# Eight-core decoder layer: gate and pool projections by batches of 32 tokens, a kept pool half, and the second batch's merge behind the first output product

### What is the reference?

```python
proj = jnp.einsum("btd,de->bte", h, w_in[l])
xr, gate_r = proj[..., :D_RNN], proj[..., D_RNN:2 * D_RNN]
xp, g_logits = proj[..., 2 * D_RNN:2 * D_RNN + D_POOL], proj[..., 2 * D_RNN + D_POOL:]
...
# rglru_branch: conv, then r = sigmoid(xb @ w_rg + b_rg), i = sigmoid(xb @ w_ig + b_ig)
log_a = LRU_C * r * jax.nn.log_sigmoid(lru_L)
a = jnp.exp(log_a)
mult = jnp.sqrt(-jnp.expm1(2.0 * log_a))
_, h = lax.associative_scan(_lru_combine, (a, mult * i * xc), axis=1)
return h * jax.nn.gelu(gate)
...
y_a = jnp.einsum("bte,ed->btd", rglru_branch(...), w_proj_a[l])
y_b = jnp.einsum("bte,ed->btd", pool_branch(...), w_proj_b[l])
gates = jax.nn.sigmoid(g_logits)
merged = gates[..., :D_MODEL] * y_a + gates[..., D_MODEL:] * y_b
mix_out = jnp.einsum("btd,de->bte", merged, w_out[l])
h = layer_norm(ALPHA * h + mix_out, ln1_g[l], ln1_b[l])
ids, wts = peer_retrieve(hf, w_q[l], sub_keys[l])       # 8 heads, top 16 of 128 x 128 keys
ffn = peer_experts(hf, ids, wts, expert_u[l], expert_v[l])   # gathers 128 expert rows a token
h = layer_norm(ALPHA * h + ffn, ln2_g[l], ln2_b[l])
```

### What was edited?

- Gate logits and the pool product take two batches of 32 tokens by four groups of 256 columns (eight products of 32 x 256 a tile for two of 64 x 512), so their results lie as the output product's do; the recurrent projection likewise, each batch in its own bank, with the second batch of the last two chunks behind the first batch.
- ScalarE takes the decays of chunks 4 to 7 between the gates' tanhs, VectorE squares them ahead of the multipliers (chunks 6 and 7 into other buffers), and the tanhs of the logits change their order.
- VectorE takes the gated pool product in two halves (between recurrences 5 and 6, and behind 7); its transposes are copied to SBUF by ScalarE, and VectorE adds them to the recurrent half's transposes in one instruction a batch.
- Of the second batch the transposes, the sum, the input residual and most of the output product come behind the first batch's output product, and the masks behind the first batch's normalisation. ScalarE takes a square root of a constant ahead of the first deviation.

Declarations of semaphores are left out of the diff.

```diff
--- before.py
+++ after.py
@@ -101,7 +101,8 @@
 DIAGS = 4
-OUT_ORDER = (0, 1, 4, 5, 2, 3, 6, 7)
+OUT_ORDER = tuple(range(8))
+YA_LATE = 2
 def logits(fill):
@@ -126,6 +127,7 @@
 RNN = [("x", 0), ("x", 1), ("x", 2), ("x", 3), ("g", 0), ("x", 4), ("x", 5), ("g", 1), ("x", 6), ("x", 7),
        ("g", 2), ("g", 3)]
 SQUARED = (4, 5, 6, 7)
+SQUARE_CHUNK = {6: 3, 7: 1}
 RNN_AT = {name: m for m, name in enumerate(RNN)}
...
@@ -335,8 +338,8 @@
         X_BANK, RI_BANK = (0, 1), (2, 3, 4)
         TR_BANK = ((6, 7), (2, 3), (4, 5), (2, 3), (4, 5))
         GR_BANK, GELT_BANK, GLA_BANK, GLB_BANK = 7, (7, 5), 6, 7
-        XP_BANK, POOLT_BANK, MIXT_BANK, YB_BANK, YA_BANK, O_BANK = 5, 5, 5, 5, 4, (3, 2)
-        MGT_BANK, PST_BANK, H1T_BANK = (0, 1), (4, 6, 4, 4), ((0, 1), (0, 1))
+        XP_BANK, POOLT_BANK, MIXT_BANK, YB_BANK, YA_BANK, O_BANK = 5, 5, 5, 5, (4, 1), (3, 2)
+        MGT_BANK, PMGT_BANK, PST_BANK, H1T_BANK = (0, 6), 7, (4, 6, 4, 4), ((0, 1), (0, 1))
         Q_BANK, QT_BANK, S_BANK, F_BANK = (5, 5, 3, 3), (3, 3, 2, 2), (6, 4, 6, 0), (5, 3)
         COLS_BANK, LN_BANK, DUP_BANK, WARM_BANK = 7, 7, ((0, 1), (1, 7)), 2
         QUARTERS = HD // 2
@@ -482,9 +485,24 @@
             def own_rows(k):
                 return ht32[:, k, PW - OWN:PW]
+            def batch_tile(kind, k, b, out, stationary, start, stop):
+
+                tile = ring[:, ring_slot((kind, k)), :]
+                for g in range(GROUPS):
+                    last = mm(out[g * BATCH:(g + 1) * BATCH, :], stationary[:, b * BATCH:(b + 1) * BATCH],
+                              tile[:, g * GC:(g + 1) * GC], start=start, stop=stop)
+                return last
+
+            def batches_product(kind, k, bank, stationary, total):
+                pe.wait_ge(*ring_full((kind, k)))
+                for b in range(2):
+                    last = batch_tile(kind, k, b, ps[:, bank, b * GC:(b + 1) * GC], stationary,
+                                      k == 0 and b == 0, k == total - 1 and b == 1)
+                last.then_inc(used, 1)
+
             def logits_of(fill):
                 for kind, k in logits(fill):
-                    own_product(kind, range(k, k + 1), GLA_BANK if kind == "gla" else GLB_BANK, own_rows, C)
+                    batches_product(kind, k, GLA_BANK if kind == "gla" else GLB_BANK, own_rows(k), C)
             def row_transposes(t):
                 pe.wait_ge(h_ready, t + 1)
@@ -624,40 +642,48 @@
             gates_of(3)
             logits_of(5)
             pe.wait_ge(mixt_ready, POOL_GROUPS)
-            own_product("yb", range(POOL_GROUPS), YB_BANK, lambda g: mixt[:, g, :], POOL_GROUPS)
-
-            pe.wait_ge(alpha_ready, 1)
-            pe.wait_ge(ri_evac, 4 * C)
-            for b in range(2):
+            for g in range(POOL_GROUPS):
+                batches_product("yb", g, YB_BANK, mixt[:, g, :], POOL_GROUPS)
+
+            def input_residual(b):
                 for k in QUERY_ORDER:
                     mm(ps[k // 2 * BATCH:(k // 2 + 1) * BATCH, O_BANK[b], k % 2 * P:(k % 2 + 1) * P],
                        own_rows(k)[:, b * BATCH:(b + 1) * BATCH], alpha_ident[:, :], start=k % 2 == 0, stop=False)
-            def merged_out(j):
-                return ps[:, MGT_BANK[j // 2], j % 2 * P:(j % 2 + 1) * P]
-
-            for c in range(C):
+            def ya_tile(c, b):
+                pe.wait_ge(*ring_full(("ya", c)))
+                return batch_tile("ya", c, b, ps[:, YA_BANK[b], 0:GC], yat[:, c, :], c == 0, c == C - 1)
+
+            def half_transposed(bank, source, b):
+
+                for j in range(2):
+                    at = b * GC + j * P
+                    last = nc.tensor.transpose(ps[:, bank, at:at + P], source[:, at:at + P], ident[:, :])
+                return last
+
+            pe.wait_ge(alpha_ready, 1)
+            pe.wait_ge(ri_evac, 4 * C)
+            input_residual(0)
+            for c in range(C - YA_LATE):
                 pe.wait_ge(ya_ready, c + 1)
-                own_product("ya", range(c, c + 1), YA_BANK, lambda k: yat[:, k, :], C)
+                ya_tile(c, 0)
+                ya_tile(c, 1).then_inc(used, 1)
             pe.wait_ge(thb_ready, 1)
-            for j in range(HD // P):
-                mm(merged_out(j), thb[:, j * P:(j + 1) * P], ident[:, :], start=j % 2 == 0, stop=False)
-            for b in range(2):
-                pe.wait_ge(mrg_ready, b + 1)
-                for j in (2 * b, 2 * b + 1):
-                    last = mm(merged_out(j), tha[:, j * P:(j + 1) * P], ident[:, :], start=False, stop=j % 2 == 1)
-                last.then_inc(mgt_done, 1)
-
-            def chunk_of(t):
-
-                def rows(k):
-                    at = (k % 4) * P + (k // 4) * OWN
-                    return t[:, at:at + OWN]
-                return rows
-
-            pe.wait_ge(mgt_act, 1)
+            half_transposed(PMGT_BANK, thb, 0).then_inc(pool_done, 1)
+            for c in range(C - YA_LATE, C):
+                pe.wait_ge(ya_ready, c + 1)
+                last = ya_tile(c, 0)
+            last.then_inc(ya_done, 1)
+            ya_tile(C - 2, 1).then_inc(used, 1)
+            pe.wait_ge(mrg_ready, 1)
+            half_transposed(MGT_BANK[0], tha, 0).then_inc(mgt_done, 1)
+            ya_tile(C - 1, 1).then_inc(used, 1)
+
+            def merged_rows(b, k):
+                at = b * GC + k % 2 * P + k // 2 * BATCH
+                return mgt[:, at:at + BATCH]
+
             pe.wait_ge(wo_in, 16 * C)
-            merged_rows = chunk_of(mgt)
             def grouped(bank, stationary, moving, start, stop):
@@ -667,11 +693,9 @@
                 return last
             def output_product(b, ks):
+                pe.wait_ge(mgt_ready, b + 1)
                 for k in ks:
-                    if b == 0 and k == 2:
-                        pe.wait_ge(mgt_dve, 1)
-                    last = grouped(O_BANK[b], merged_rows(k)[:, b * BATCH:(b + 1) * BATCH], wo[:, k, :], False,
-                                   k == OUT_ORDER[-1])
+                    last = grouped(O_BANK[b], merged_rows(b, k), wo[:, k, :], False, k == OUT_ORDER[-1])
                 return last
             def collected(n):
@@ -738,17 +762,21 @@
                         j % BATCH_SLOTS == BATCH_SLOTS - 1).then_inc(v_used, 1)
             output_product(0, OUT_ORDER).then_inc(o_done, 1)
-            output_product(1, OUT_ORDER[0:1])
-            pe.wait_ge(mask_ready, GROUPS + 1)
+            pe.wait_ge(thb_ready, 2)
+            pe.wait_ge(pool_kept, 1)
+            half_transposed(PMGT_BANK, thb, 1).then_inc(pool_done, 1)
+            pe.wait_ge(mrg_ready, 2)
+            half_transposed(MGT_BANK[1], tha, 1).then_inc(mgt_done, 1)
+            pe.wait_ge(same_ready, 1)
             collected(0)
-            output_product(1, OUT_ORDER[1:4])
+            input_residual(1)
             normal_transposes(0)
             query_product(0, 0)
-            output_product(1, OUT_ORDER[4:5])
+            output_product(1, OUT_ORDER[0:1])
             query_transposes(0)
-            output_product(1, OUT_ORDER[5:6])
+            output_product(1, OUT_ORDER[1:2])
             scores(0)
-            output_product(1, OUT_ORDER[6:8]).then_inc(o_done, 1)
+            output_product(1, OUT_ORDER[2:8]).then_inc(o_done, 1)
             pe.wait_ge(ln_in, 16 * GROUPS)
             pe.wait_ge(pick_ready, GROUPS)
             norm_rows(0)
@@ -756,6 +784,7 @@
             query_transposes(1)
             scores(1)
             pe.wait_ge(h1_ready, 1)
+            pe.wait_ge(mask_ready, GROUPS)
             duplicated(0)
             residual(0)
             pe.wait_ge(ce_ready, 1)
@@ -886,14 +915,14 @@
                     act.wait_ge(ri_done, 8 * ((c - 4) // 2) + 8)
                 S_.activation(xc_hi[:, c % 4, :], X[:, c, :], ACT.Copy).then_inc(xc_hi_done, 1)
-            def gates_out(n, outputs=range(4)):
+            def gates_out(n, outputs=range(4), halves=range(2)):
                 if n >= 2:
                     act.wait_ge(mm_done, 2 * n - 2)
                     act.wait_ge(gi_done, 2 * n - 2)
                 for o in outputs:
-                    for half in range(2):
+                    for half in halves:
                         u = 8 * n + 2 * o + half
                         act.wait_ge(ri_done, u + 1)
                         b = (o // 2) * C + 2 * n + o % 2
@@ -999,28 +1028,41 @@
             x_out(7, 0)
             xc_high(6)
             x_out(7, 1)
+            gates_out(2, (0,))
             weight_high(11)
-            gates_out(2, range(3))
+            gates_out(2, (1,))
+            decayed(4)
+            gates_out(2, (2,), (0,))
             xc_high(7)
+            gates_out(2, (2,), (1,))
+            decay_tanh(4)
             gates_out(2, (3,))
-            decay(4)
             decay(5)
-            gates_out(3, (0, 1))
+            gates_out(3, (0,))
             decayed(6)
-            gates_out(3, (2,))
+            gates_out(3, (1,))
+            decayed(7)
+            gates_out(3, (2,), (0,))
```

(95 more changed lines are left out.)

### What does the profiler show before the change?

The page is one execution under the profiler, slowest core; times in us unless marked ns, Lnnn a source line. Parts: engine busy times, 40 slices in busy tenths (PEclk is TensorE's granted clock), DMA queues, the critical chain, the costliest instruction groups (busy, mean ns, idle before and its releaser), DMA issues.

```text
span 361.3 us, 5404 instructions; the slowest of 8 cores (358.9 to 361.3 us)
## 1 busy us (share of the span) xinstructions
PE 237.5 (66%) x2014; PEld 144.5 (40%) x2014; DVE 244.7 (68%) x613; ACT 129.8 (36%) x275; POOL 88.4 (24%) x95
## 2 busy tenths in 40 slices
PE   5999999999999999864346635165342153333574
PEld 4766799897898445440012111022010010000242
DVE  2689979598587972659895445986367974444454
ACT  3697536868859911135120100311031210000002
POOL 0000000000040500352326523147243083352500
PEclk9999999999999999966558586568555555555589
DMA  7999999995979999499999999999999999999991
GB/s 182 312 322 324 317 336 330 320 327 195 284 237 303 318 343 345 153 278 316 336 346 335 343 336 336 335 336 335 331 337 324 341 328 346 339 336 345 307 346 53
DMA packets 22490, 111.21 MB, mean 308 GB/s; under 512 B 3088, under 2 KB 3504, under 8 KB 14400
## 3 DMA queue, kind: packets, MB, share of 16 engines
q0 software_dynamic: 10928, 72.37, 59.7%
q1 hardware_dynamic: 11296, 38.37, 33.1%
q10 hardware_dynamic: 240, 0.13, 0.1%
HBM read 110.61 MB, written 0.26 MB: 307 GB/s over the span
## 4 chain that ended last, share of the span: by engine, by line
DMA 37%; PE 30%; DVE 19%; issue 7%; POOL 3%; ACT 3%; DVEq 0%; POOLq 0%
DMA uv<-uv_d,idx 31%; PE ps L465 6%; PE ps L665 5%; PE ps L467 5%; PE ps L466 5%; DMA uv<-uv_d,last_idx 4%; PE ps L472 4%; POOL uv L449 3%; DVE M L1257 2%; DMA htown<-xs_d 1%; PE ps L518 1%; DVE ht_lo L1130 1%; DVE h L1138 1%; PE ps L501 1%; PE ps L602 1%
## 5 line engine op out<-in xcount | busy, mean ns | idle before, releaser
L665 PE MATMUL ps<-uv,diag 128*32 128x256 f32 x512 | 61.2, 566 | 107.9 <-DVE diag L1492 107.7
L1485 DVE CUSTOM_DVE_ANT_0 junk<-h1dup,uv 128x1024 f32<-128x1024 f32 x64 | 78.5, 1226 | 65.1 <-DMA uv<-uv_d,idx 60.7
L449 POOL DMA_INDIRECT uv<-uv_d,idx x62 | 74.2, 1196 | 133.2 <-PE ps L665 100.5
L665 PEld LDWEIGHTS ps<-uv,diag 128*32 128x32 f32 x512 | 12.6, 132 | 149.7 <-DVE diag L1492 147.7
L1071 ACT ACTIVATE gz<-z 128x1 f32<-128x1 f32 x64 | 12.6, 202 | 131.2 <-DVE z L1485 130.9
L465 PE MATMUL ps<-ht_hi,whi 128*128 128x256 f32 (+1 forms) x128 | 37.1, 290 | 0.9 <-DVE ht_lo L1130 0.9
L467 PE MATMUL ps<-ht_hi,wlo 128*128 128x256 f32 (+1 forms) x128 | 36.5, 285 | 0.0
L466 PE MATMUL ps<-ht_lo,whi 128*128 128x256 f32 (+1 forms) x128 | 36.3, 284 | 0.0
L420 POOL DMA_DIRECT2D wo<-wo_d x8 | 4.4, 578 | 104.3 <-PE ps L467 104.3
L465 PEld LDWEIGHTS ps<-ht_hi,whi 128*128 128x128 f32 x128 | 24.1, 188 | 5.1 <-DVE ht_lo L1130 2.7
L466 PEld LDWEIGHTS ps<-ht_lo,whi 128*128 128x128 f32 x128 | 24.1, 188 | 0.0
(11 more groups left out here) (198 smaller groups left out, 403.7 us busy)
## 6 DMA issues: line engine op xcount, KB each, us to landing
ring<-wgl_d SPq DMA_DIRECT2D x16, 512.0 KB, 17.8
ring<-wq_d SPq DMA_DIRECT2D x16, 512.0 KB, 14.8
ring<-wrnn_d SPq DMA_DIRECT2D x12, 512.0 KB, 17.8
ring<-wgr_d SPq DMA_DIRECT2D x8, 512.0 KB, 15.2
ring<-wpa_d SPq DMA_DIRECT2D x8, 512.0 KB, 7.4
wo<-wo_d POOLq DMA_DIRECT2D x8, 512.0 KB, 11.9
ring<-wxp_d SPq DMA_DIRECT2D x4, 512.0 KB, 15.7
ring<-wpb_d SPq DMA_DIRECT2D x4, 512.0 KB, 15.8
```

The lines of the kernel that those rows point to most:

```text
L449: G.indirect_dma_start(uv[j % BUFS][:, :], None, uv_d, bass.IndirectOffsetOnAxis(ap=idx[:, j:j + 1], axis=0))\
L665: last = mm(ps[g * BATCH:(g + 1) * BATCH, bank, 0:GC], stationary, moving[:, g * GC:(g + 1) * GC], start=start, stop=stop)
L1485: V.tensor_tensor_reduce(junk[:, :], h1dup[:, j // BATCH_SLOTS, :], uv[j % BUFS][:, 0:D], 1.0, 0.0, ALU.mult, ALU.add, z[:, j:j + 1]).then ...
```

### How long did it take before?

| | before |
|---|---|
| time, median of 3 | 366.04 us (365.39 to 366.88) |
| the profiled execution | 363.44 us, span of its slowest core 361.3 us |
| span of the other cores | 358.9 to 359.8 us |
| mean granted TensorE clock of the cores | 0.763 to 0.776 |
| busy | PE 66%, DVE 68%, ACT 36%, POOL 24% |
| chain that ended last | DMA 37%, PE 30%, DVE 19%, issue 7%, POOL 3%, ACT 3% |

### What happened to the run time?

The edit cost 0.71% of the run time.

| | before | after |
|---|---|---|
| time, median of ten runs each | 365.56 us (364.12 to 366.88) | 368.03 us (367.12 to 369.42) |
| ratio, 95% interval | | 1.0071 (1.0048 to 1.0093) |
| the profiled execution | 363.44 us | 367.12 us |
| spans of cores 0 to 3 | 361.3, 358.9, 359.2, 359.7 us | 361.1, 361.1, 361.9, 363.1 us |
| spans of cores 4 to 7 | 359.6, 358.9, 359.8, 359.1 us | 365.3, 363.6, 364.7, 365.3 us |

The change made the kernel 0.7% slower. Runs in which one die is over 1% longer than the other at a lower granted clock are called slow, and all ratios here are taken without them.

A forecast was written before the change was run, and what follows sets the result against it. It took the expert rows' transfers to set the end, with savings before the first index counting nearly one for one. Terms: -0.1 - 0.8 + 0.25 + 0.4 = -0.25, and 0.3 us more gained: 365.5 us, range 364.0 to 367.0.

The forecast's parts named there:

- The step that failed: End of the kernel: queues full once the first gathers are out, so serial time saved before the first index comes off nearly one for one.
- Start of the last four recurrences: ScalarE's new order of decays and tanhs ahead of VectorE's recurrences: about 0.5 us gained, not 1.4; net 0.1 with the pool half.
- The pool half among them: Half of the gated pool product between recurrences 5 and 6: costs VectorE 0.4 us.
- Merge: From the last product's start to the output product: 2.25 us instead of 3.09, so 0.8 us won.
- Gate logits and pool product by batches of 32 tokens: Projections over 16 logit tiles, where TensorE is full: two 32-row batches for one 64-row tile, 0.4 us lost.
- The four transposes in the pause of the statistics: Behind the first output product, four transposes (about 1.05 us) in the statistics' 0.8 us: 0.25 us lost.
- Masks and copies off VectorE's path: Masks and copies that leave VectorE's path: 0.3 us more gained.
- The rival that had the right time for a wrong reason: Query products: pauses and 32-column loads pull the granted clock down, about 368 us; chance of slower 0.13.

### Why the prediction of 365.5 us was wrong

**The main cause of the loss.** The change moved six of the eight tiles of the second batch's output product between the first scores and the second query product of the first batch. They take 2.77 us of TensorE where two tiles had taken 1.05, so that query product ends 5.2 us behind the start of the first gather's issue instead of 3.5. There it falls under the eight gathers that GpSimd issues back to back, one every 1.24 us, and the increment by which TensorE reports it becomes visible 7.5 to 7.9 us late, on the four cores of one die. On core 4 the product ended at 153.71, ScalarE's copy started at 161.32, the first dot product went from 160.2 to 167.9 and the ninth gather from 165.7 to 173.5, and from 194 to 196 us the DMA queues moved 61 GB/s instead of 344. From the first gather to the end the held die takes 2.7 us longer than the other in the mean (217.0 and 214.3 us). Over all ten runs of the change the median core span is 365.4 us on that die and 361.3 on the other, and 362.3 us in fifteen runs of the kernel before. With this one move made alone in the kernel before, the kernel took 369.25 us (ratio 1.0125 to the kernel before, which took 365.3 beside it). In the changed kernel (368.03 us, ratio 1.0071), with the query product put back ahead of the six tiles it took 366.36 us (1.0023), and with the third gather made to wait for the query and the fifth for the duplicated rows 366.39 us (1.0041).

**The step that failed.** The prediction held that, once the gathers are out, the queues are full to the end, and that "what the serial stretch before the first index saves comes off the total nearly one for one". It therefore priced the move of the output product only in the pause of the statistics ahead of the index, and gave no price to the six tiles behind the scores. In their place the runs showed an increment 7.5 to 7.9 us late and queues that were not full: 61 GB/s from 194 to 196 us. The kernel before showed it in small already: on cores 0 to 3 the same increment was 1.2 to 1.4 us late, and that of the second scores 4.5 to 6.2 us. But no row that the forecast rested on lay behind the first index.

**Point by point, ahead of the index** (on the five cores with a steady clock; the traces of before and after):

- Start of the last four recurrences: 0.5 us earlier was forecast, and they start 0.47 us earlier (3.48 us behind the end of the last gate product instead of 3.95). The pool half among them costs 0.33 us; 0.4 was forecast. Right.
- Merge (from the last product of the recurrent branch to the output product): 0.8 us was forecast. From the start of VectorE's output for the last recurrent chunk to the output product are 2.58 us instead of 3.37, so 0.79 won. Right.
- Gate logits and pool product by batches of 32 tokens: 0.4 us of loss forecast, 0.2 measured between the first and the last gate product.
- The four transposes in the pause of the statistics: 0.25 us of loss forecast, none measured (0.04 us won).
- Masks and copies off VectorE's path: 0.3 us of gain forecast, none seen; VectorE stood idle for 2.06 us behind them in the kernel before, and the stretch from the first query's copy to the first gather is 3.69 us in both kernels.
- Together 0.55 us was forecast and the first gather comes 0.78 us sooner after the first gate product (92.15 us for 92.93). This part was right but for its small terms; it was worth 0.2%.

**The rival that had the right time for a wrong reason.** The prediction named a fall of the granted clock during the query products, at 368 us, as the strongest way to a slower kernel. The fall did occur, on three of eight cores: 0.59 and 0.56 in the windows from 139 to 143 us, where the product took 5.26 us instead of 3.66. It costs such a core 1.6 to 1.7 us ahead of its first gather. The Trainium skill ("TensorE: Matmul & The Clock Gate", section "What's actually happening") names two levels, 1.2 and 2.4 GHz. The trace agrees with two such levels: at these means between them the product took 1.44 times its time at the full clock. But the fall is not what set the time. One core with the fall and without the held increment spans 361.1 us, and two cores with the held increment and without the fall span 363.6 and 364.7 us. Where both came together it adds: the two slowest cores, both at 365.3 us, had both.

**How the delay is read.** On core 4, ScalarE's wait of 10.40 us ahead of the query's copy is put down to "remote", and the product that it waits for had ended 7.6 us before the copy. This is neither work nor another core: no core exchanges anything here. The Trainium skill ("Perfetto Trace Analysis", section "Tensor Engine Instruction (MATMUL, LD_WEIGHTS)") says that a matmul's end in a profile is estimated, and that its increment is pushed only once PSUM has acknowledged the writes. The trace agrees with the order of the two and shows how near they normally are: 0.07 us from the modelled end to ScalarE's start on core 0, for the same product at the same time.

**What stays open.** What inside the chip holds the increments was not found; shown are when (only under the burst, with the product's own place unchanged), where (the cores of one die) and when they are let go. A program fetch is excluded by the run in which TensorE's program was made 112 instructions longer ahead of the product: the same product was held in another place of the program. And with the gathers made to wait and TensorE's program unchanged it was not held. It is not shown what decides which increments under the burst are held, nor which die.

No run shows the change with its increments on time and at no other price. With the query product put ahead, other increments were held on one die; with the gathers made to wait, the queues moved 292 GB/s for 18 us on core 0. So it is open whether the 0.78 us that the first gather gains would have come off the total.

From the first gather to the end the undisturbed cores of the change take 213.3 to 215.0 us, and the cores of the kernel before took 211.4 to 212.9. This is no second loss that the runs show: the trace of the kernel before is of an execution 2.1 us below its median time. Over all runs the undisturbed cores of the change have a median span of 361.3 us, against 362.3 in the kernel before, which was measured in another session.

### What carries over to other kernels?

That the transfers are the limit behind the first output does not make work free that is moved there: whatever lets the first buffers come free (here query, scores, rows, dot product) is still on the path of the ninth gather. Put fill-in work behind the last hand-over that this chain needs, and look how late increments become visible, not only when products end, while GpSimd issues a run of gathers back to back. And take the rows for a forecast from both sides of the point to which work is moved, on all cores and not on the slowest alone, and see whether the profiled execution is a typical one before its end is compared.

### What the hardware did that was not expected

- While GpSimd issued eight gathers back to back (0.94 us each, 1.24 us apart), the increment of TensorE's query product was not seen by waiting engines until the burst had ended: it was 7.4 to 7.9 us late in three kernels (the change, the late tiles alone, the longer program). Where the last issue began at 158.67, 156.65, 157.94 and 158.03 us, the increments were seen at 161.30, 159.82, 160.44 and 161.09, so 2.5 to 3.2 us after it; with a burst of six, 2.2 to 2.6 us after the sixth. The products themselves were not slowed (3.64 to 3.69 us in the change), and ScalarE's increment of the query copy, in the burst on core 0 of the kernel before, took 0.01 us.
- Not every increment of TensorE under the burst is held that long. On core 0 of the kernel before, the query product's came 1.3 us late, that of the query's transposes, due 2.2 us later, after 0.01 us, and that of the scores, due 1.1 us later again, 5.95 us late.
- It strikes the four cores of one die and leaves the other four without any (0.05 us at most): cores 4 to 7 in the profiled run of the change, cores 0 to 3 in those of the kernel before, of the longer program, of the late tiles alone and of the query product put ahead. By the spans, the die stays the same from run to run of a kernel: the same one is the longer in all ten runs of the change, all five with the longer program and all four with the late tiles alone.
- Nothing was held over 0.8 us before 160 us once the gathers behind the second waited for the query.
- The granted clock fell to its lower level while PE was busy 1.85 of 2 us (139 to 141) and 2.00 of 2 us (141 to 143), after a stretch with 1.98 busy of 3 us; it fell on three of eight cores that run the same program, and core 0, with the same 1.98 of 3 us, kept the full clock.
